# Leaving out the constant products on TensorE during expert routing in both layers of a two-layer transformer

**Profile.** The page is one execution under the profiler, slowest core; times in us unless marked ns, Lnnn a source line. Parts: engine busy times, 40 slices in busy tenths (PEclk is TensorE's granted clock), DMA queues, the critical chain, the costliest instruction groups (busy, mean ns, idle before and its releaser), DMA issues.

```text
span 1301.0 us, 13618 instructions
## 1 busy us (share of the span) xinstructions
PE 1194.8 (92%) x5006; PEld 494.4 (38%) x5008; DVE 453.5 (35%) x933; ACT 178.5 (14%) x375; POOL 73.4 (6%) x86
## 2 busy tenths in 40 slices
PE   6999999899999999999888899899999999988888
PEld 3444445545333333333233366543333333322322
DVE  4196776476221112211111147551112211122212
ACT  2211216621000000000000011310000000000000
POOL 0013100010000000000000000000000000000000
PEclk9999999999999999999999999999999999999999
DMA  9948759376999999999999997689999999999996
GB/s 353 385 183 347 277 190 398 128 312 263 422 421 421 423 421 422 422 422 422 423 421 420 420 406 313 251 323 421 421 422 421 422 422 421 422 422 422 421 422 263
DMA packets 80938, 485.59 MB, mean 373 GB/s; under 512 B 6146, under 2 KB 7682, under 8 KB 31748
## 3 DMA queue, kind: packets, MB, share of 16 engines
q1 hardware_dynamic: 79168, 481.91, 90.6%
q10 hardware_dynamic: 1732, 3.16, 0.7%
HBM read 484.00 MB, written 1.05 MB: 373 GB/s over the span
## 4 chain that ended last, share of the span: by engine, by line
PE 55%; SPq 28%; DMA 9%; DVE 3%; ACT 2%; issue 2%; POOL 0%; DVEq 0%; ACTq 0%
SPq L325 23%; PE PS L834 17%; PE PS L853 9%; PE PS L644 8%; SPq L333 5%; DMA ring<-in_moe_w_up 4%; PE PS L861 4%; DMA ring<-in_pool_w_group 3%; PE PS L614 2%; PE PS L1018 2%; PE PS L716 2%; PE PS L1043 2%; DMA ring<-in_attn_w_in 2%; DVE TMP L1801 1%; PE PS L823 1%
## 5 line engine op out<-in xcount | busy, mean ns | idle before, releaser
L834 PE MATMUL PS<-ring,KQH 128*64 128x512 f32 x2048 | 456.1, 594 | 23.4 <-DMA ring<-in_moe_w_up 21.8
L853 PE MATMUL PS<-ring,KQH 128*64 128x512 f32 x1024 | 233.8, 598 | 43.0 <-DVE TMP L1801 27.3
L834 PEld LDWEIGHTS PS<-ring,KQH 128*64 128x64 f32 x2048 | 148.8, 137 | 318.5 <-issue 267.2
L1819 DVE TENSOR_TENSOR KQH<-KQH,PS 128x256 f32<-128x256 f32 x64 | 39.0, 609 | 419.5 <-ACT KQH L1251 419.5
L853 PEld LDWEIGHTS PS<-ring,KQH 128*64 128x64 f32 x1024 | 70.8, 136 | 165.7 <-issue 128.0
L861 PE MATMUL PS<-TMP,KQH 128*128 128x512 f32 x256 | 126.4, 618 | 1.6 <-DVE TMP L1801 1.6
L1251 ACT ACTIVATE KQH<-PS 128x256 f32<-128x256 f32 x62 | 23.8, 384 | 685.0 <-PE PS L834 685.0
L644 PE MATMUL PS<-ring,KQH 128*128 128x512 f32 x256 | 114.0, 593 | 0.0
L1801 DVE TENSOR_TENSOR TMP<-PS,KQH 64x512 f32<-64x512 f32 x64 | 44.1, 689 | 132.3 <-PE PS L853 112.3
L1801 DVE TENSOR_TENSOR TMP<-PS,TMP 64x512 f32<-64x512 f32 x64 | 44.1, 689 | 132.2 <-PE PS L853 112.3
L474 POOL COPY KQH<-KQH 128x512 f32 x62 | 38.1, 616 | 818.6 <-PE PS L834 757.8
(11 more groups left out here) (249 smaller groups left out, 770.2 us busy)
## 6 DMA issues: line engine op xcount, KB each, us to landing
ring<-in_moe_w_gate SPq DMA_DIRECT2D x128, 1024.0 KB, 25.5
ring<-in_moe_w_up SPq DMA_DIRECT2D x128, 1024.0 KB, 26.4
ring<-in_moe_w_down SPq DMA_DIRECT2D x64, 2048.0 KB, 27.3
ring<-in_ada_w SPq DMA_DIRECT2D x23, 2048.0 KB, 12.7
ring<-in_attn_w_in SPq DMA_DIRECT2D x2, 4096.0 KB, 12.6
ring<-in_attn_w_in SPq DMA_DIRECT2D x2, 2048.0 KB, 21.2
ring<-in_attn_w_out SPq DMA_DIRECT2D x1, 4096.0 KB, 23.9
ring<-in_pool_w_in SPq DMA_DIRECT2D x1, 4096.0 KB, 34.4
```

The source lines that it names most:

```text
L834: ins = mm(PS[64 * f:64 * f + 64, 4, :], xs[:, k, 0:SLOTS], gu_w[s][:, :, k, 256 * f:256 * f + 256], start=k == 0, stop=k == KC - 1)
L853: ins = mm(PS[64 * f:64 * f + 64, 6, :], lhs, dn_w[s][:, c, 512 * f:512 * f + 512], start=c == 0, stop=c == 3)
```

**Timings so far.**

| what | value |
|---|---|
| median of the timed runs | 1301.65 us |
| the profiled execution | 1302.79 us, span 1301.0 us |
| TensorE busy | 1194.8 us, 92% |
| VectorE busy | 453.5 us, 35% |
| transfers on the 16 DMA engines | 485.59 MB, mean 373 GB/s |
| DMA in most of the experts' slices | 420 to 423 GB/s |
| constant products (L764) | x28 passes, 592 ns median, 286.6 to 840.1 us |
| layer 1: products of expert 0 begin | 846.65 us |
| layer 1: first freed slot part, its transfer issued | 850.95 us |
| granted clock of TensorE, mean | 0.995 |

**Computes.**

```python
def route(h_flat, router_w, router_b):
    logits = (h_flat @ router_w).astype(jnp.float32) + router_b.astype(jnp.float32)
    probs = jax.nn.softmax(logits, axis=-1).reshape(n, N_EXPERT_GROUPS, EXPERTS_PER_GROUP)
    group_score = lax.top_k(probs, TOP_K)[0].sum(-1)
    g_sel = jnp.argmax(group_score, axis=-1)
    in_group = probs[jnp.arange(n), g_sel]
    vals, idx = lax.top_k(in_group, TOP_K)
    experts = g_sel[:, None] * EXPERTS_PER_GROUP + idx
    gates = vals / jnp.sum(vals, axis=-1, keepdims=True)
    return experts, gates
...
def expert_block(args):
    xb, e = args
    return (jax.nn.silu(xb @ w_gate[e]) * (xb @ w_up[e])) @ w_down[e]
...
for i in range(DEPTH):
    ...
    x = x + g1 * y                                   # y: attention or pooling
    h2 = modulate(rms_norm(x, norm2_g[i]), sh2, s2)
    out = moe(h2.reshape(-1, D), router_w, router_b, moe_w_gate[i], moe_w_up[i], moe_w_down[i])
    x = x + g2 * out.reshape(B, L, D)
```

**Modification.** Both calls of `stay_busy` in `route_products`, and the function itself, are taken out. `route_products` runs once for each layer, so fourteen products (28 passes) are gone. Nothing waited for them, and nothing read their bank's contents.

```diff
-            def stay_busy(count, b):
-
-                for _ in range(count):
-                    mm(bank(b), ones, const[:, 0:512], start=True, stop=True)
-
...
                 ins.then_inc(rt_mm, 1)
-                stay_busy(5, 7)
                 pe.wait_ge(lg_ready, L.l + 1)
                 ada_fin(LATE[L.l])
                 pe.wait_ge(rt_sel, L.l + 1)
...
                 mm(PS[:, 2, 0:32], tri, chosen[:, 0, :], start=False, stop=True)
                 mm(PS[:, 2, 32:64], tri, chosen[:, 1, :], start=True, stop=True).then_inc(rt_cnt, 1)
-                stay_busy(2, 7)
```

**After the run.** The kernel needs nearly the same time, 0.19% more.

With the constant products gone the kernel takes 1304.49 us (median of 10 runs, 1301.0 to 1305.62), against 1302.45 us (10 runs, 1299.41 to 1303.32, the three named above among them) for the kernel before. The medians lie 2.0 us apart. The ratio is 1.0019, with a 95% interval of 1.001 to 1.0027: slower by about 2.5 us, and clear of zero. The profiled execution has 1304.56 us and a span of 1302.8 us, 1.8 us over the span before. TensorE's busy time fell from 1194.8 to 1187.0 us, its mean granted clock from 0.995 to 0.989.

The account below looks back on a forecast made before the run. Weight stream bounds the experts; logits, selection, counts, gather, first expert bound routing. Slow gather 1.9 us, counts 0.2, against 0.9 earlier start and some hidden waits: net about 0.9 per layer, 1.8 on 1301.65, so 1303.5 us, range 1300.6 to 1308.5.

Parts of the forecast that it names:

- the same within 0.2%: Whole kernel: time within 0.2% of the kernel before, chance 0.55, against 0.07 for faster and 0.38 for slower.
- Where the delay goes: Routing: slots full, DMA engines still by 842 us, so a gather delay reaches the end one for one per layer.
- The first batch is off the path: Behind the logits: 4.54 us of passes not on the path, since TensorE idles 1.15 us afterwards for VectorE's choice.
- The clock's price: Gather beginning at half clock: about 0.24 us per product instead of 0.12, about 16 slow, 1.9 us more.
- the size that was allowed for: Counts in routing: they may take 0.2 us longer.
- The idle time: TensorE in routing without the batches: idle over 3 us before the counts and about 2 us behind them.
- The gain of 0.9 us from an earlier gather: Behind the counts: without the constant passes, which run until about 841.1 us, the gather could start up to 0.9 us sooner.
- The strongest way to slower: Gather's short gaps keep the clock low into expert 0: about 3.5 us per layer, 1309 us; slower overall had 0.38.

**Why the prediction was right in its time, and where its sum was off.**

**The main cause.** The kernel became slower, by a ratio of 1.0019 (1.001 to 1.0027; 2.0 us between the medians, 2.5 us by the ratio), because TensorE's granted clock was 0.50 (the level of 1.2 GHz) in the first half of the gather of tokens ahead of the experts, in both layers. The products were 0.21 us apart instead of 0.12 us, and expert 0 began 0.63 us later in layer 0 and 0.55 us later in layer 1, counted from the layer's first router product. With the constant products kept in place but narrowed from 512 to 32 columns, the kernel took 1304.04 us, as slow as without them; with only the two directly ahead of the gather left out it took 1303.98 us, against 1301.69 us before. So it is the busy time directly ahead of the gather that was paid for. Profiled executions show the same, taken from the first router product of layer 0 to the end of the span: 1016.3 to 1016.4 us in the three kernels that keep the two products, with full width, directly ahead of the gather, and 1017.9 to 1018.2 us in the three that don't.

The forecast, 1303.5 us with "the same within 0.2%" as the likeliest outcome, held: 1304.49 us and 1.0019, just inside the 0.2%, though the interval reaches beyond.

**Where the delay goes: right.** The prediction held that the three slots of the weight ring are full at that point and the DMA engines stand still until half of expert 0 is done, so a late gather reaches the end one for one. The first transfer into a freed slot of layer 1 was issued at 851.96 instead of 850.51 us, 1.45 us later, and the span grew by 1.8 us. Of these, 0.26 us lie ahead of all that was changed, and 0.35 us behind the start of expert 0 in layer 1; two single executions don't say more on them.

**The first batch is off the path: right, as far as the profiled executions show.** It was taken to be free, since TensorE waited for VectorE's choice behind it. With the first batch alone left out, expert 0 began 19.50 and 19.49 us after the first router product, against 19.48 us before. But the median of that kernel was 1302.90 us, 1.2 us over before (ratio 1.0009, interval 1.0 to 1.0018), and what its slower executions lost was not traced. The part ahead of routing, unchanged, differed by 3.3 us among the profiled executions, so this may be no loss in routing at all; a small share of the first batch stays open.

**The clock's price: right in kind, too high for a layer.** The prediction had 0.24 us for a product of the gather at half clock, measured 0.21; it had 16 slow products, and about 19 in layer 0 and 16 in layer 1 were slow; the clock was back 4.6 and 3.9 us after the gather began, where 4 us were forecast. That is some 1.5 us of slower products in a layer, which showed as only 0.63 and 0.55 us. The rest was hidden by VectorE: it finishes the low parts 15.4 us after the first router product (15.6 us in layer 1 after the change), and without them no block of the gather can be finished. The first gathered block then left PSUM 0.28 us later than before in layer 0, and the rest of the gather added 0.35 us; in layer 1 these were 0.51 and 0.04 us. In layer 1 the clock fell during the five small count products, which cost 0.2 us, just the size that was allowed for; layer 0 was spared.

The idle time was misread in one place: over 3 us were forecast before the counts, and 1.8 and 2.0 us came. The modulation product ahead of the counts has a wait of its own, of 1.8 us, for the input of the exponential, and behind it ran at half clock, 3.66 and 3.43 us instead of 1.88 us. This took up the rest of the gap and cost nothing by itself, since VectorE's choice came later still.

Of TensorE's two levels the Trainium skill, TensorE: Matmul & The Clock Gate, Part 1, says that "the default state is throttled, and activity releases the throttle", and puts back-to-back products at their columns over 1.2 GHz when cold. By that the 256 columns of a gather product give an estimate of 0.213 us, and this trace agrees with 0.21 us.

**The gain of 0.9 us from an earlier gather: the step that failed.** The prediction saw that the second batch, at half clock, ran on behind the first selection matrix, and booked 0.9 us per layer for its going, as a part of the sum. Nothing of it arrived. With one more constant product that held the clock at 1.00, the second batch was over early and the gather began at once; TensorE then waited 0.78 us for VectorE's low parts, and expert 0 began 19.49 and 19.44 us after the first router product, as before, with 1301.45 against 1301.69 us (ratio 1.0, interval 0.9991 to 1.0009). The gather has two conditions, the selection matrices and the low parts, and the later one governs. The term should have been zero, and the price of the slow clock smaller by what the same wait hid; the two errors nearly cancelled, 0.9 us net for a layer forecast and about 0.6 measured. That the sum came near is luck in this part.

**The strongest way to slower did not come.** It had the clock low into expert 0, for 3.5 us a layer and 1309 us. The windows show the clock back before the gather's end, at 302.5 and 845.2 us, and the 32 passes of expert 0 took 7.09 us as before.

**What is left.** The two layers' own losses add up to 1.2 us in the profiled execution, and the time from layer 0's first router product to the end grew by 1.5 us, while the medians differ by 2.0 us and the ratio by 2.5. Whether that remainder is lost in the gather of other executions is not shown. The ten executions of the kernel after spread over mean clocks of 0.987 to 0.992, and the two with the lowest were the slowest (1305.17 and 1305.62 us at 0.987, against 1301.0 us at 0.992), but that does not place the loss: the clock also fell ahead of routing, and with only the two products ahead of the gather left out, five executions at the same 0.992 took anything from 1301.88 to 1306.89 us.

**What to carry to other kernels.**

Products whose result nobody reads can be worth their place where TensorE waits for another engine and then has work on the critical path: here it was busy time directly ahead of that work that counted, and narrow products didn't give it. Before booking a gain from an earlier start, list every wait of the work that follows; here the second one, on VectorE's low parts, took all of 0.9 us. For the same reason a slow clock costs only what the slowed products add behind their last wait, here 0.6 us of some 1.5. And to see an effect of 1.5 us where executions differ by more, compare the traces from the last event ahead of the change: the total times hid here what the times from that event on showed.

**What the runs showed of the hardware.**

The granted clock could fall behind short idle times. It fell in the kernel before with 1.15 us of idle between the modulation product and the counts, and not once in the routing when one constant product had cut that to 0.28 and 0.31 us. In every stretch without a change inside it stood at 0.50 or at 1.00. The modulation product, four passes of 512 columns, took 1.88 to 1.98 us at full clock and 3.43 to 3.68 us at half. A fall that ended as the gather began, as in the kernel before, cost nothing that can be measured: expert 0 began 19.48 us after the layer's first router product with it, and 19.49 and 19.44 us without it, with medians of 1301.69 and 1301.45 us.
